# A two-layer decoder step: the token rows and the first fetched head of the expert layer are prepared earlier

## The chip, the cores and the metric

One core of a Trainium2 chip runs the whole step as one program. The metric is the time of one execution in microseconds on the device. Engines are named as in the profile: PE multiplies matrices, DVE is VectorE, ACT is ScalarE, POOL is GpSimd, SP issues most transfers.

## What is computed

One inference step of a decoder with two layers, for one prompt of 512 tokens and 8 sequences of 8 new tokens: 576 tokens of width 1024, all in float32. Layer 0 mixes tokens with a state-space scan and sliding-window attention, layer 1 with an RWKV scan. After each mixer comes an expert layer (PEER), and this is what the change concerns:

```python
def block_fn(xb):
    q = (xb @ w_q).reshape(blk, PEER_HEADS, 2, PEER_HALF)
    s = jnp.einsum('thcd,hcnd->thcn', q, sub_keys).astype(jnp.float32)
    ...
```

For each token and each of 8 heads, the query is scored against two sets of 128 keys. From each set the 16 best are kept, and of their 256 sums again the 16 best; each is one of 128 x 128 experts, and a softmax over the 16 sums gives the gates. An expert is one row u and one row v of width 1024: the layer adds gate x gelu(x . u) x v, summed over heads and chosen experts, to the token.

## The kernel before

`peer_experts` runs once for each layer; its tiles have the prefix `fg_` in layer 0 and `gg_` in layer 1. It handles the tokens in two ways at the same time.

**Dense tokens**: 256 of the prompt's tokens pass all 16384 experts, in 128 blocks of 128 experts (`NBLK`). For block b, SP loads 128 rows of U (`du`, `rows_u`, two buffers) and of V (`dv`, `rows_v`). PE turns the U rows (`turn_rows`, line 991), ACT copies them out (line 857), PE multiplies them with the tokens (`hidden`, line 1013), ACT takes the gelu (line 876), DVE multiplies with the dense gates (`product`, line 752), and PE multiplies with the V rows (`output`, line 1022). PE's order in the loop is turn_rows(b + 1), hidden(b), output(b - 1).

**Fetched tokens**: the other 320 (two tiles of 128 and one of 64, the last packed as two heads side by side) fetch only the experts chosen. A step n is one set of 128 rows: POOL gathers 128 rows of U (line 477) into one of 6 slots, and `LAG` = 20 steps later 128 rows of V (line 484) into 6 others. DVE makes the dot products with the token-order rows `px` (line 764) and adds the weighted V rows into `xacc` (line 782). There are `NSET` = 320 sets, in 20 units of 16. A U gather waits until the slot's dot six steps earlier is done, so the steps pace the gathers. `steps_of(b)` spreads the 340 steps over blocks `SB0` = 3 to 127, and DVE works in one order, block by block: product(b), then parts of the selection, then steps.

Ahead of the loop come two stages. In the **dense heads** PE makes queries and scores, head by head, for the dense tokens and the first half (c = 0) of the fetched tokens' scores, and DVE selects the dense tokens' experts (`dense_select`). In the **builds**, DVE makes two one-hot rows for each of the 256 dense tokens (lines 739 and 740, with a ring of 8 tokens), PE multiplies four tokens' one-hots at a time into a 128 x 128 gate plane (`build`, 64 of them, line 1004), and ACT copies them out: the gates of the first 32 blocks stay in `gates`, the others go through `late` (line 868) to a scratch tensor (SP, line 529). Between the builds PE makes the second half (c = 1) of the fetched tokens' scores, head j // 8 at builds j % 8 = 0, 2 and 5; the last are at build 61.

The selection for the fetched tokens (`sparse_part`) is cut into 16 parts for each head, placed in blocks by `parts_at`: head 0 in blocks 0 to 2, before the first step, the others ahead of their use. Part 8 needs an exponential from ACT (`gate`, line 836), and part 15 writes the indices (`idx`, line 732) for which POOL's gathers wait. POOL also waits until all scores are done (`scs_done`), as the gather slots lie on the weights and keys of the earlier stages.

The tile `late` lies on `px`. So `px` is written after the last build only: PE turns the tokens from `hT` in six half rows (line 991, out `fg_pt`, in `f_hT`), and ACT copies them to `px` (line 913) once the gate stores have left it. SP then copies the packed tile's half to the upper partitions (line 540) and goes on with du(2).

Of the kernel before, what the change touches and what calls it, by code (L numbers as in the profile page):

```python
# [13 lines left out]
P = 128  # L14
# [5 lines left out]
NS = NB * DS  # L20
# [283 lines left out]
NPART = 16  # L304
SB0 = 3
GATE0 = DTILES + 2
PX0 = GATE0 + NGB


def turn_batch(b):  # L310
    return DTILES if b == 0 else PX0 + 4 + 2 * b


def turns_done(b):
    return DTILES + 2 if b == 0 else DTILES + 2 + 2 * (GTILES + 1) + 2 * b

# [10 lines left out]
def parts_at():  # L327

    at, last = {}, -1
    for h in range(PH):  # L330
        if h == 0:
            lo, hi = 0, SB0 - 1
        else:
            hi = [b for b in range(NBLK) if first_set(h) - 10 in steps_of(b)][0]
            lo = max(last + 1, hi - NPART + 1)
        for p in range(NPART):
            at.setdefault(lo + (hi - lo + 1) * p // NPART, []).append((h, p))
        last = hi
    return at


# [4 lines left out]
def peer_experts(nc, name, layer, hT, w_q, sub_keys, u_rows, v_rows, u_tab, v_tab, x_dram, g_dram, ident, iota128, iota16,  # L346
# [9 lines left out]
    with Phase(nc, name) as ph:  # L356
# [44 lines left out]
        qTs = xacc[:, 2, 0:2 * STOK].rearrange("p (b t) -> p b t", b=2)  # L401
        late = px[:, 0:2, :].rearrange("p a d -> p (a d)")[:, 0:2 * NLATE * QI * TG].rearrange(
            "p (g q i t) -> p g q i t", g=2, q=NLATE, i=QI)
# [57 lines left out]
        with engines(nc) as block:  # L461
            @block.gpsimd
            def _(pool):
                for h in range(PH):
                    for a in range(2):
                        pool.wait_ge(hit_done, 2 * h + a + 1)
                        pool.tensor_tensor(hit[:, a, 0:2, :, :], hit[:, a, 0:2, :, :],
                                           bc(itopf[:, h % 2, 0:2, a, None, :], [P, 2, TOPK, TOPK]), ALU.mult
                                           ).then_inc(look_done, 1)
                pool.wait_ge(scs_done, 2 * PH)  # L470
                for n in range(NSET + LAG):
                    if n < NSET:
                        if n % TOPK == 0 and UNITS[n // TOPK][0] == 0:
                            pool.wait_ge(idx_done, UNITS[n // TOPK][1] + 1)
                        if n >= NSLOT:
                            pool.wait_ge(dot_done, n - NSLOT + 1)
                        pool.indirect_dma_start(  # L477
                            out=ug[:, n % NSLOT, :], out_offset=None, in_=u_rows,
                            in_offset=bass.IndirectOffsetOnAxis(ap=index(n), axis=0)).then_inc(u_in[n % NSLOT], 16)
                    if n >= LAG:  # L480
                        m = n - LAG
                        if m >= NSLOT:
                            pool.wait_ge(v_done, m - NSLOT + 1)
                        pool.indirect_dma_start(  # L484
                            out=vg[:, m % NSLOT, :], out_offset=None, in_=v_rows,
                            in_offset=bass.IndirectOffsetOnAxis(ap=index(m), axis=0)).then_inc(v_in[m % NSLOT], 16)

            @block.sync
            def _(sp):
# [35 lines left out]
                rows_u(0)  # L525
                rows_u(1)
                for g in range(NTG):
                    sp.wait_ge(ev_done, GATE0 + 2 * (g + 1))
                    sp.dma_start(g_dram[:, :, g, :], late[:, g % 2, :, :, :].rearrange("p q i t -> p q (i t)")
                                 ).then_inc(late_out[g % 2], 16)  # L530
# [7 lines left out]
                rows_v(1)  # L538
                sp.wait_ge(ev_done, PX0 + 6)
                sp.dma_start(px[NS:P, 2, :], px[0:NS, 2, :]).then_inc(px_high, 16)  # L540
                for b in range(NBLK):
# [26 lines left out]
            def _(dve):  # L568
# [116 lines left out]
                def sparse_part(h, p):  # L685
# [6 lines left out]
                    if p == 0:  # L692
                        if h == 0:
                            dve.wait_ge(ss_done, 2 * PH)
                        first_tops(nt, s)
# [39 lines left out]
                def one_hots():  # L735
                    for t in range(DTOK):
                        if t >= OHR and t % GB == 0:
                            dve.wait_ge(oh_used, (t - OHR) // GB + 1)
                        dve.tensor_scalar(ohj[:, t % OHR, :], iota128, selT[:, 1, t:t + 1], None, ALU.is_equal)
                        dve.tensor_scalar(ohi[:, t % OHR, :], iota128, selT[:, 0, t:t + 1],  # L740
                                          selT[:, 2, t:t + 1], ALU.is_equal, ALU.mult).then_inc(oh_made, 1)

                def product(b):
# [10 lines left out]
                def dot(g):  # L754
                    s, k = g // TOPK, g % TOPK
                    r, h = UNITS[s]
                    if g == first[r]:
                        dve.wait_ge(ev_done, PX0 + 6)
                        if r == 2:
                            dve.wait_ge(px_high, 16)  # L760
# [37 lines left out]
                dense_finish(PH - 1)  # L798
                dve.wait_ge(ev_done, DTILES)
                one_hots()  # L800
# [18 lines left out]
            def _(act):  # L819
# [58 lines left out]
                def sparse_gelu(s):  # L878
# [3 lines left out]
                    act.activation(ge[:, s % 2, :], act_in[:, s % 2, :], ACT.Gelu).then_inc(ge_done, 1)  # L882

                for h in range(PH):
                    dense_queries(h)
# [3 lines left out]
                    else:  # L889
                        sparse_scores(h - 1)  # L890
                        sparse_queries(h)
                        dense_scores(h)
                        gate(h - 1)
                sparse_scores(PH - 1)
                gate(PH - 1)
                for r in range(DTILES):
                    act.wait_ge(tr_done, r + 1)
                    act.activation(selT[:, :, r * P:(r + 1) * P], pt[:, r, 0:3, :], ACT.Copy).then_inc(ev_done, 1)
                turned_rows(0)
                for j in range(NGB):  # L900
# [3 lines left out]
                    if j % 8 == 5:  # L904
                        sparse_scores(PH + j // 8)
                for c in range(2):
                    act.wait_ge(late_out[c], 16 * NTG // 2)
                for r in range(3):
                    m = P if r < 2 else NS
                    for c in range(2):  # L910
                        k = 2 * r + c
                        act.wait_ge(tr_done, DTILES + 2 + k + 1)
                        act.activation(px[0:m, r, 512 * c:512 * c + 512].rearrange("p (k d) -> p k d", k=4),
                                       pt[0:m, (PX0 + k) % 2, :, :], ACT.Copy).then_inc(ev_done, 1)
                ready = {}
# [14 lines left out]
            def _(pe):  # L930
# [56 lines left out]
                def turn(n, m, srcs):  # L987
# [4 lines left out]
                    last.then_inc(tr_done, 1)  # L992

                def turn_rows(b):
                    pe.wait_ge(du_in[b % 2], 16 * (b // 2 + 1))
# [30 lines left out]
                for h in range(PH):  # L1026
# [5 lines left out]
                    else:  # L1032
                        sparse_scores(h - 1)
                        sparse_queries(h, (0, 1))
                        dense_scores(h)
                sparse_scores(PH - 1)
                pe.wait_ge(gate_done, PH)
                for r in range(DTILES):
                    turn(r, P, [sel[:, 3 + r, a, :, :].rearrange("p h k -> p (h k)") for a in range(3)])
                turn_rows(0)  # L1040
                for j in range(NGB):
# [6 lines left out]
                    build(j)  # L1048
                for r in range(3):
                    t0, m = COL_OF[SROWS[r]], TILES[SROWS[r]][1]  # L1050
                    for c in range(2):
                        turn(PX0 + 2 * r + c, m, [hT[:, 4 * c + k, t0:t0 + m] for k in range(4)])
                pe.wait_ge(ss_done, 2 * PH)
# [2498 lines left out]
```

## Time and profile before

| what | value |
|---|---|
| median of 3 runs | 5242.24 us (5238.84 to 5251.09) |
| the profiled execution | 5241.73 us, its span 5239.9 us |
| PE, DVE, ACT, POOL busy | 82%, 61%, 19%, 38% |
| DMA moved | 1126.71 MB, 215 GB/s in the mean |
| gathers (software queue) | 671.17 MB, other transfers 452.09 MB |
| block loop, layer 0 | first product 1184.36 us, last output at about 2407 us |
| block loop, layer 1 | first product 3983.42 us, last output at about 5208 us |
| one transfer of a block or a gather | 512 KB |

A share of busy time is a mean over stages with different limits. The table's 82% of PE and 215 GB/s come from stages in which one or the other is full, so the prediction reads each stage by itself. Each layer has the same stages; times below are those of layer 0 where nothing else is said.

### The profile page before, as it was taken

To read this page: it belongs to the slowest core of one execution; us is meant where nothing else is said; L and a number is where in the kernel's file an instruction comes from. 1 tells how busy PE (TensorE), PEld (TensorE's weight loads), DVE (VectorE), ACT (ScalarE), POOL (GpSimd) and SP (SyncE) were. 2 spreads that over 40 slices of the span, in tenths; PEclk is the share of its full clock that TensorE was granted. 3 is DMA by queue.
4 is the path that set the end of the run, shared out by engine and by line. 5 is a ranking of instruction groups with operands and counts; after the bars stand their busy time and mean duration, and the time that the engine had idled before them with its cause. 6 is when DMAs were issued, how large, how long until landed. Compare 5 with 4: busy or idle time off the path is not lost. (4 is left out here: it accounts for less than half of the span.)

```text
span 5239.9 us, 54881 instructions
## 1 busy us (share of the span) xinstructions
PE 4310.4 (82%) x19446; PEld 3114.5 (59%) x19446; DVE 3194.3 (61%) x7195; ACT 1020.2 (19%) x2112; POOL 1972.4 (38%) x1564
## 2 busy tenths in 40 slices
PE   6986678899888888886885999874889888888886
PEld 5464446676555555554564888763666555555554
DVE  1315621897887888774129333244597788888875
ACT  0113210152111111111113222100143111111111
POOL 0001410104666666661004333111002666666663
PEclk9987679999999999997797888756899999999998
DMA  2331022238999999995110000102326999999998
GB/s 92 89 75 33 2 92 73 71 111 324 409 409 409 409 409 405 408 392 183 42 61 9 1 1 1 19 27 70 105 73 223 408 409 409 409 408 408 407 406 311
DMA packets 461746, 1126.71 MB, mean 215 GB/s; under 512 B 71933, under 2 KB 211934, under 8 KB 461015
## 3 DMA queue, kind: packets, MB, share of 16 engines
q0 software_dynamic: 184320, 671.17, 32.3%
q1 hardware_dynamic: 277158, 452.09, 24.8%
q8 instruction: 154, 2.52, 0.2%
q14 instruction: 114, 0.93, 0.1%
HBM read 1071.34 MB, written 54.47 MB: 215 GB/s over the span
## 5 line engine op out<-in xcount | busy, mean ns | idle before, releaser
L477 POOL DMA_INDIRECT gg_rows<-in_peer_u,gg_idx x320 | 415.6, 1299 | 385.5 <-DVE gg_act_in L764 165.4
L477 POOL DMA_INDIRECT fg_rows<-in_peer_u,fg_idx x320 | 408.7, 1277 | 397.0 <-DVE fg_act_in L764 179.0
L1022 PE MATMUL gg_out<-gg_dv,gg_gl 128*128 128x512 f32 x1024 | 465.6, 598 | 33.8 <-DVE gg_gl L752 33.7
L1022 PE MATMUL fg_out<-fg_dv,fg_gl 128*128 128x512 f32 x1024 | 466.8, 599 | 29.6 <-DVE fg_gl L752 29.6
L1013 PE MATMUL fg_hid<-f_hT,fg_uT 128*128 128x256 f32 x2048 | 488.9, 394 | 0.0
L1013 PE MATMUL gg_hid<-g_hT,gg_uT 128*128 128x256 f32 x2048 | 487.8, 393 | 0.0
L782 DVE SCALAR_TENSOR_TENSOR fg_xacc<-fg_rows,fg_wgt,fg_xacc 128x1024 f32<-128x1024 f32 x320 | 411.5, 1286 | 118.5 <-DMA fg_rows<-in_peer_v,fg_idx 108.1
L782 DVE SCALAR_TENSOR_TENSOR gg_xacc<-gg_rows,gg_wgt,gg_xacc 128x1024 f32<-128x1024 f32 x320 | 411.5, 1286 | 115.4 <-DMA gg_rows<-in_peer_v,gg_idx 102.9
L764 DVE CUSTOM_DVE_ANT_0 gg_rows<-gg_rows,gg_px 128x1024 f32<-128x1024 f32 x320 | 391.0, 1224 | 84.7 <-DMA gg_rows<-in_peer_u,gg_idx 82.2
L764 DVE CUSTOM_DVE_ANT_0 fg_rows<-fg_rows,fg_px 128x1024 f32<-128x1024 f32 x320 | 391.1, 1225 | 83.0 <-DMA fg_rows<-in_peer_u,fg_idx 79.8
L484 POOL DMA_INDIRECT gg_rows<-in_peer_v,gg_idx x320 | 371.0, 1159 | 176.1 <-DVE gg_xacc L782 95.3
L1013 PEld LDWEIGHTS fg_hid<-f_hT,fg_uT 128*128 128x128 f32 x2048 | 399.1, 200 | 54.2 <-issue 0.5
L484 POOL DMA_INDIRECT fg_rows<-in_peer_v,fg_idx x320 | 363.4, 1136 | 179.0 <-DVE fg_xacc L782 102.1
L1013 PEld LDWEIGHTS gg_hid<-g_hT,gg_uT 128*128 128x128 f32 x2048 | 398.3, 200 | 53.9 <-issue 0.5
L1022 PEld LDWEIGHTS gg_out<-gg_dv,gg_gl 128*128 128x128 f32 x1024 | 193.5, 191 | 235.2 <-issue 230.1
L1022 PEld LDWEIGHTS fg_out<-fg_dv,fg_gl 128*128 128x128 f32 x1024 | 194.5, 192 | 230.7 <-issue 225.3
L991 PE MATMUL fg_pt<-top_cm,fg_du 128*128 128x128 f32 x1024 | 150.7, 295 | 141.7 <-DMA fg_du<-in_peer_u 141.5
L991 PE MATMUL gg_pt<-top_cm,gg_du 128*128 128x128 f32 x1024 | 150.4, 294 | 141.0 <-DMA gg_du<-in_peer_u 140.7
L991 PEld LDWEIGHTS fg_pt<-top_cm,fg_du 128*128 128x128 f32 x1024 | 123.9, 150 | 232.2 <-DMA fg_du<-in_peer_u 211.1
L991 PEld LDWEIGHTS gg_pt<-top_cm,gg_du 128*128 128x128 f32 x1024 | 123.5, 150 | 231.8 <-DMA gg_du<-in_peer_u 210.0
L857 ACT ACTIVATE gg_uT<-gg_pt 128x512 f32<-128x512 f32 x256 | 140.5, 594 | 571.6 <-PE gg_pt L991 571.5
L857 ACT ACTIVATE fg_uT<-fg_pt 128x512 f32<-128x512 f32 x256 | 140.5, 594 | 564.9 <-PE fg_pt L991 564.6
(621 smaller groups left out, 7161.1 us busy)
## 6 DMA issues: line engine op xcount, KB each, us to landing
fg_du<-in_peer_u SPq DMA_DIRECT2D x128, 512.0 KB, 9.0
fg_dv<-in_peer_v SPq DMA_DIRECT2D x128, 512.0 KB, 6.8
gg_du<-in_peer_u SPq DMA_DIRECT2D x128, 512.0 KB, 9.0
gg_dv<-in_peer_v SPq DMA_DIRECT2D x128, 512.0 KB, 6.8
scratch_gates<-fg_px SPq DMA_DIRECT2D x32, 384.0 KB, 3.0
fg_gates<-scratch_gates SPq DMA_DIRECT2D x24, 512.0 KB, 9.1
scratch_gates<-gg_px SPq DMA_DIRECT2D x32, 384.0 KB, 3.0
gg_gates<-scratch_gates SPq DMA_DIRECT2D x24, 512.0 KB, 9.0
```

The source lines that it names most:

```text
L477: pool.indirect_dma_start(out=ug[:, n % NSLOT, :], out_offset=None, in_=u_rows, in_offset=bass.IndirectOffsetOnAxis(ap=index(n), axis=0)). ...
L484: pool.indirect_dma_start(out=vg[:, m % NSLOT, :], out_offset=None, in_=v_rows, in_offset=bass.IndirectOffsetOnAxis(ap=index(m), axis=0)). ...
L764: dve.tensor_tensor_reduce(out=ug[:, g % NSLOT, :], in0=ug[:, g % NSLOT, :], in1=px[:, r, :], scale=1.0, scalar=0.0, op0=ALU.mult, op1=ALU ...
L782: dve.scalar_tensor_tensor(xacc[:, r, :], vg[:, g % NSLOT, :], wgt[:, s % 2, k:k + 1], xacc[:, r, :], ALU.mult, ALU.add).then_inc(v_done, 1)
L857: act.activation(uT[:, b % 2, 4 * c:4 * c + 4, :], pt[:, n % 2, :, :], ACT.Copy).then_inc(ev_done, 1)
L991: last = pe.transpose(pt[0:m, n % 2, k, :], src, ident[:, :])
L1013: last = pe.matmul(hid[:, b % 2, 0:DTOK], uT[:, b % 2, k, :], hT[:, k, STOK:NTOK], start=(k == 0), stop=(k == KD - 1))
L1022: last = pe.matmul(out[:, r, 512 * c:512 * c + 512], gl[:, b % 2, r * P:(r + 1) * P], dv[:, b % 2, 512 * c:512 * c + 512], start=(b == 0), ...
```

## The change

- The six half rows of `px` are turned and copied in the dense heads 1 to 6, one in each, behind that head's dense scores. SP's copy to the upper partitions follows them, ahead of the gate stores.
- `late` lies on two of the slots for V rows, `rows[10:12]`. ACT no longer waits for the gate stores; POOL waits for them before the fifth V gather (m = 4), which is the first to write there.
- Head 0's 16 parts are run by DVE between the one-hots, one after every twelfth token from token 32 to 212; ACT takes their exponential at build 31. A part 0 now waits for its own head's scores only.
- `SB0` is 0: the 340 steps are spread over blocks 0 to 127.
- The numbers by which PE and ACT count their turned groups change accordingly.

```diff
-SB0 = 3
-GATE0 = DTILES + 2
-PX0 = GATE0 + NGB
+SB0 = 0
+SEL0 = 6
+ROW0 = SEL0 + DTILES
+GATE0 = ROW0 + 2
 
 
 def turn_batch(b):
-    return DTILES if b == 0 else PX0 + 4 + 2 * b
+    return ROW0 if b == 0 else GATE0 + NGB - 2 + 2 * b
 
 
 def turns_done(b):
-    return DTILES + 2 if b == 0 else DTILES + 2 + 2 * (GTILES + 1) + 2 * b
+    return ROW0 + 2 + 2 * b
 
 
...
-        if h == 0:
-            lo, hi = 0, SB0 - 1
-        else:
+        if h:
             hi = [b for b in range(NBLK) if first_set(h) - 10 in steps_of(b)][0]
             lo = max(last + 1, hi - NPART + 1)
-        for p in range(NPART):
-            at.setdefault(lo + (hi - lo + 1) * p // NPART, []).append((h, p))
-        last = hi
+            for p in range(NPART):
+                at.setdefault(lo + (hi - lo + 1) * p // NPART, []).append((h, p))
+            last = hi
     return at
+
+
+def part_token(t):
+
+    p = (t - 32) // 12
+    return p if t >= 32 and t % 12 == 8 and p < NPART else None
...
-        late = px[:, 0:2, :].rearrange("p a d -> p (a d)")[:, 0:2 * NLATE * QI * TG].rearrange(
+        late = rows[:, 10:12, :].rearrange("p a d -> p (a d)")[:, 0:2 * NLATE * QI * TG].rearrange(
...
+                        if m == 4:
+                            for c in range(2):
+                                pool.wait_ge(late_out[c], 16 * NTG // 2)
...
                 rows_u(0)
                 rows_u(1)
+                sp.wait_ge(ev_done, SEL0)
+                sp.dma_start(px[NS:P, 2, :], px[0:NS, 2, :]).then_inc(px_high, 16)
                 for g in range(NTG):
                     sp.wait_ge(ev_done, GATE0 + 2 * (g + 1))
                     sp.dma_start(g_dram[:, :, g, :], late[:, g % 2, :, :, :].rearrange("p q i t -> p q (i t)")
...
                 rows_v(1)
-                sp.wait_ge(ev_done, PX0 + 6)
-                sp.dma_start(px[NS:P, 2, :], px[0:NS, 2, :]).then_inc(px_high, 16)
...
                     if p == 0:
-                        if h == 0:
-                            dve.wait_ge(ss_done, 2 * PH)
+                        dve.wait_ge(ss_done, PH + h + 1)
                         first_tops(nt, s)
...
                         dve.tensor_scalar(ohj[:, t % OHR, :], iota128, selT[:, 1, t:t + 1], None, ALU.is_equal)
                         dve.tensor_scalar(ohi[:, t % OHR, :], iota128, selT[:, 0, t:t + 1],
                                           selT[:, 2, t:t + 1], ALU.is_equal, ALU.mult).then_inc(oh_made, 1)
+                        if part_token(t) is not None:
+                            sparse_part(0, part_token(t))
...
                     if g == first[r]:
-                        dve.wait_ge(ev_done, PX0 + 6)
+                        dve.wait_ge(ev_done, SEL0)
...
-                dve.wait_ge(ev_done, DTILES)
+                dve.wait_ge(ev_done, SEL0 + DTILES)
                 one_hots()
...
+                def half_row(n):
+                    r, c, m = n // 2, n % 2, P if n < 4 else NS
+                    act.wait_ge(tr_done, n + 1)
+                    act.activation(px[0:m, r, 512 * c:512 * c + 512].rearrange("p (k d) -> p k d", k=4),
+                                   pt[0:m, n % 2, :, :], ACT.Copy).then_inc(ev_done, 1)
...
                         gate(h - 1)
+                        if h <= SEL0:
+                            half_row(h - 1)
...
                 for j in range(NGB):
@@ -903,15 +920,8 @@
                         sparse_queries(PH + j // 8)
                     if j % 8 == 5:
                         sparse_scores(PH + j // 8)
-                for c in range(2):
-                    act.wait_ge(late_out[c], 16 * NTG // 2)
-                for r in range(3):
-                    m = P if r < 2 else NS
-                    for c in range(2):
-                        k = 2 * r + c
-                        act.wait_ge(tr_done, DTILES + 2 + k + 1)
-                        act.activation(px[0:m, r, 512 * c:512 * c + 512].rearrange("p (k d) -> p k d", k=4),
-                                       pt[0:m, (PX0 + k) % 2, :, :], ACT.Copy).then_inc(ev_done, 1)
+                    if j == 31:
+                        gate(PH)
...
+                def half_row(n):
+                    r, c = n // 2, n % 2
+                    t0, m = COL_OF[SROWS[r]], TILES[SROWS[r]][1]
+                    turn(n, m, [hT[:, 4 * c + k, t0:t0 + m] for k in range(4)])
...
                         dense_scores(h)
+                        if h <= SEL0:
+                            half_row(h - 1)
...
-                    turn(r, P, [sel[:, 3 + r, a, :, :].rearrange("p h k -> p (h k)") for a in range(3)])
+                    turn(SEL0 + r, P, [sel[:, 3 + r, a, :, :].rearrange("p h k -> p (h k)") for a in range(3)])
...
                     build(j)
-                for r in range(3):
-                    t0, m = COL_OF[SROWS[r]], TILES[SROWS[r]][1]
-                    for c in range(2):
-                        turn(PX0 + 2 * r + c, m, [hT[:, 4 * c + k, t0:t0 + m] for k in range(4)])
```

## Rows read from the trace of the kernel before

**Rows 1.** The page, part 2: GB/s in 40 slices of 131 us.
```profile
GB/s 92 89 75 33 2 92 73 71 111 324 409 409 409 409 409 405 408 392 183 42 61 9 1 1 1 19 27 70 105 73 223 408 409 409 409 408 408 407 406 311
```

**Rows 2.** Windows: length, busy PE, PEld, DVE, ACT, POOL (count), PEclk, DMA, GB/s.
```profile
1065.00:1155.00 90.00, 87.87 (x520) 70.30 (x519) 88.59 (x388) 55.95 (x116) 0.00 (x0) 1.00 0.37 107
1175.00:1180.00 5.00, 5.00 (x25) 3.94 (x24) 0.00 (x0) 2.97 (x5) 0.00 (x0) 0.50 1.01 302
1190.00:1195.00 5.00, 5.00 (x21) 2.94 (x21) 4.62 (x30) 2.79 (x5) 0.00 (x0) 1.00 0.07 10
1400.00:1500.00 100.00, 83.05 (x314) 56.39 (x314) 84.39 (x175) 14.15 (x31) 66.98 (x56) 0.94 1.03 409
```

**Rows 3.** PE's timeline: start, length, line, operation, count, [idle before, releaser].
```profile
1174.55 3.71 PE L991 MATMUL fg_pt<-top_cm,f_hT 128*128 128x128 f32 x16 [3.35 <-ACT fg_px L913]
...
1185.64 1.10 PE L991 MATMUL fg_pt<-top_cm,fg_du 128*128 128x128 f32 x8 [1.79 <-DMA fg_du<-in_peer_u]
...
1193.47 1.04 PE L991 MATMUL fg_pt<-top_cm,fg_du 128*128 128x128 f32 x8
...
1201.23 1.04 PE L991 MATMUL fg_pt<-top_cm,fg_du 128*128 128x128 f32 x8
...
1219.29 1.09 PE L991 MATMUL fg_pt<-top_cm,fg_du 128*128 128x128 f32 x8 [2.38 <-DMA fg_du<-in_peer_u]
```

**Rows 4.** DVE's timeline, head 0's selection: first and last row of each stretch.
```profile
1184.70 0.87 DVE L574 MAX8 fg_top<-fg_s_sp 128x8 f32<-128x128 f32 x4
...
1190.40 0.40 DVE L605 MAX8 fg_best<-fg_cand 128x8 f32<-128x88 f32 x2
...
1191.18 0.08 DVE L610 MATCH_VALUE_LOAD fg_pos<-fg_best,fg_cand 128x8 f32 x1
...
1195.34 0.19 DVE L641 TENSOR_TENSOR fg_rank<-fg_partf,fg_base 128x32 f32<-128x32 f32 x1
...
1198.82 1.29 DVE L644 TENSOR_TENSOR fg_hit<-fg_rank,top_cm 128x512 f32<-128x512 f32 x2
...
1203.52 0.19 DVE L732 TENSOR_TENSOR fg_idx<-fg_sel 128x32 uint32<-128x32 f32 x1
```

**Rows 5.** DVE's timeline: the first and the last of 512 one-hots.
```profile
1047.96 0.29 DVE L739 TENSOR_SCALAR fg_dv<-top_cm,fg_selT 128x128 f32<-128x128 f32 x1 [2.16 <-ACT fg_selT L898]
...
1168.02 0.34 DVE L740 TENSOR_SCALAR fg_dv<-top_cm,fg_selT 128x128 f32<-128x128 f32 x1
```

**Rows 6.** Timelines of ACT and DVE: dense head 7's scores copied, then taken.
```profile
1025.99 0.60 ACT L831 ACTIVATE fg_xacc<-fg_out 128x512 f32<-128x512 f32 x1 [0.45 <-PE fg_out L961]
...
1028.69 0.87 DVE L574 MAX8 fg_top<-fg_xacc 128x8 f32<-128x128 f32 x4
```

**Rows 7.** POOL's timeline: the second U gather of layer 0.
```profile
1206.05 0.94 POOL L477 DMA_INDIRECT fg_rows<-in_peer_u,fg_idx  x1 [0.30 <-issue]
```

**Rows 8.** Line 634 in 1260 to 2330 us: ns min/median/max, starts, forms.
```profile
L634 DVE TENSOR_SCALAR fg_base<-fg_rank x6: 188/228/441, 1390.1 to 2095.8; 128x32 f32<-128x32 f32 x3, 128x48 f32<-128x48 f32 x3
```

**Rows 9.** SP's timeline at the start of the loop.
```profile
1173.61 0.59 SPq L502 DMA_DIRECT2D fg_dv<-in_peer_v  x1
...
1179.47 1.34 SPq L497 DMA_DIRECT2D fg_du<-in_peer_u  x2
```

**Rows 10.** The page, part 6: KB each, median us from issue to landing.
```profile
fg_du<-in_peer_u SPq DMA_DIRECT2D x128, 512.0 KB, 9.0
```

**Rows 11.** DVE's timeline: products of blocks 1 and 11, layers 0 and 1.
```profile
1190.84 0.43 DVE L752 TENSOR_TENSOR fg_gl<-fg_gl,fg_gates 128x256 f32<-128x256 f32 x1
...
1271.30 0.42 DVE L752 TENSOR_TENSOR fg_gl<-fg_gl,fg_gates 128x256 f32<-128x256 f32 x1 [1.36 <-ACT fg_gl L876]
...
3989.89 0.42 DVE L752 TENSOR_TENSOR gg_gl<-gg_gl,gg_gates 128x256 f32<-128x256 f32 x1
...
4070.86 0.43 DVE L752 TENSOR_TENSOR gg_gl<-gg_gl,gg_gates 128x256 f32<-128x256 f32 x1 [1.37 <-ACT gg_gl L876]
```

More of the change, by code:

```diff
@@ L896, in _ @@
                 for r in range(DTILES):
-                    act.wait_ge(tr_done, r + 1)
+                    act.wait_ge(tr_done, SEL0 + r + 1)
                     act.activation(selT[:, :, r * P:(r + 1) * P], pt[:, r, 0:3, :], ACT.Copy).then_inc(ev_done, 1)
```

## The prediction

> **What bounds the kernel now.** I read the page's slices first, then windows of busy time by stage, then timelines where two stages meet. In the slices [rows 1] two long plateaus stand at 405 to 409 GB/s: the block loops of the two expert layers, 1176 to 2407 us for the first. Everything else moves far less. Within the plateau [rows 2] the DMA is full while PE has 17 and VectorE (DVE) 16 of 100 us to spare, so there a block costs its bytes: one 512 KB transfer is 524288 B / 409 GB/s = 1.28 us, and a block needs two for the dense rows, and one U and one V row set for each step.
>
> Two stretches ahead of the plateau have other bounds. While the one-hots are made, DVE is busy 88.59 of 90 us and the DMA moves 107 GB/s [rows 2]: DVE sets the end. In the first blocks of the loop PE is the bound: du transposes of two successive blocks start 7.76 us apart [rows 3], and DMA falls to 10 GB/s in 1190 to 1195 [rows 2], because nothing can be fetched until head 0's selection has written its indices at 1203.7 [rows 4]. These idle microseconds of a DMA that is the bound later are what the change can win. The price is paid on DVE, in the stretch where DVE is the bound.
>
> **The change, part by part, for one layer.** I follow one clock: the end of the one-hots (1168.4 now [rows 5]) moves by what is added ahead of it, and the loop is then counted from there.
>
> *(a) Half rows in the dense heads.* PE gets six groups of four transposes; eight take 1.04 us [rows 3], so four take 0.52 and six 3.1. Head 7's scores are copied at 1025.99 + 0.60 = 1026.6, and DVE takes them at 1028.69 [rows 6]: 2.1 us of slack, built up over the heads in which the half rows come. 3.1 - 2.1 = **+1.0 us** (0 to 1.5). The six ScalarE copies fall between its waits for PE; without that cover they would come into the same slack. SP's new wait for the six half rows stands ahead of the 32 gate stores and all dense rows, but it ends before head 7's scores (1026), with the first one-hot at 1048 [rows 5, 6], so it costs nothing, and the px copy (256 KB) moves to a time with a free DMA.
>
> *(b) Head 0's sixteen parts between the one-hots.* On DVE they now take 1184.70 to 1190.80, 1191.18 to 1195.53 and 1198.82 to 1203.71 [rows 4]: 6.1 + 4.35 + 4.9 = 15.3 us. DVE is idle 1.41 of 90 us there [rows 2], which is 1.9 over the 120 us of this stage [rows 5]; the parts can fill it, as PE catches up during a part. So 15.3 - 1.9 = **+13.4 us** (up to 15.9, with nothing filled and 0.6 for the extra seams). The new wait for the second scores of head 0 (build 5) stands ahead of token 32's part; everything of the one-hots queues behind it, but the copy is made about when build 6 ends, before DVE may pass token 31. ScalarE's wait for the offsets at build 31 has the gate copies behind it; ScalarE is busy only 56 of 90 us [rows 2]. Both cost nothing. In the loop the parts' removal from blocks 0 to 2 wins nothing by itself, since PE sets those blocks.
>
> *(c) Gathers beside the last one-hots.* GpSimd (POOL) may start when the last scores are done (build 61), some 4 us before the end; six gathers at 1.24 us apart [rows 7] take 7.4 us, beside at most 16 tokens or 32 instructions. No row shows a one-hot beside a gather; the nearest is another tensor_scalar of DVE in the saturated loop: 188 ns at least, 228 in the middle, 441 at most [rows 8]. 32 x 0.040 = **+1.3 us** (0, as the shortest show, to 32 x 0.253 = 8.1).
>
> *(d) The seam.* Now PE turns px at the seam and waits 3.35 us for ScalarE, which waits for the gate stores; these turns and SP's wait for them go, so block 0's hidden matmuls start some 7 us earlier (3.35 + 3.71 for the sixteen matmuls [rows 3]). But block 1's follow PE's turn of du(2), which SP issues behind dv(1). Now du(2) is issued at 1179.47, after the px copy [rows 9], and PE gets it at 1185.64 [rows 3]. After: dv(1) is issued at 1173.61 for 0.59 us [rows 9], so du(2) goes at 1174.2. With no gathers in flight it would take the same 6.2 us, to 1180.4; behind everything queued (two gate stores, dv(0), x, dv(1), itself and eight gathers, some 13 transfers of 1.28 us from 1171) it lands at 1188. I take the loop's median, 9.0 us [rows 10], as the loop has gathers beside it too: 1183.2, 2.4 us earlier than now. Against it: between block 0's hidden matmuls and 1183 PE is then idle for several us. After the 3.35 us of idle now, the granted clock reads 0.50 in 1175 to 1180 [rows 2, 3], its 1.2 GHz level; five microseconds at half speed are 2.5 us of work lost. So block 1's product is **+0.1 us** against now, relative to the end of the one-hots (-5.3 with early data and a full clock, +4.9 with data at 1188). Most of what the removed px turns free is taken by the wait that stands behind them.
>
> *(e) Steps from block 0.* The plateau begins at step 21, now in block 11 and afterwards in block 8 (21 = 8 x 340/125 = 8 x 340/128, rounded down). From block 1's product to block 11's it is now 1271.30 - 1190.84 = 80.5 us, in the second layer 4070.86 - 3989.89 = 81.0 [rows 11]. After: seven blocks at 7.76, 54.3 us, as U fetches alone ask for 4.66 transfers, 6.0 us a block. **-26.4 us** in the mean.
>
> *(f) The plateau.* Steps and their bytes are the same, but three more dense blocks fall behind step 21: 3 x 2 x 1.28 = **+7.7 us** (9.4 if a third of a block comes into the tail that PE sets).
>
> The other edits have one answer: late gates in rows[10:12] are the same writes, and POOL's wait at the fifth V gather comes after 24 U gathers, long after the last gate store, so it holds up nothing; Exp and Gelu tables are loaded once less in block 1, where ScalarE waits for PE.
>
> Sum: 1.0 + 13.4 + 1.3 + 0.1 - 26.4 + 7.7 = -2.9 us a layer, -5.8 for two. The profiled execution took 5241.73 us (span 5239.9, 1.8 around it), within 0.5 of the median 5242.24. 5241.7 - 5.8 = **5236 us**.
>
> **The rivals.**
>
> *Data comes early at the seam.* If the gathers started at build 61 are mostly through when du(2) is queued, it lands at 1180.4, and if the clock stays up, (d) is -5.3. For it: DMA has 300 GB/s free at that time [rows 2]. Against it: eight gathers are 4 MB, 10 us of full DMA. -8.3 a layer: 5225 us.
>
> *Gathers and du collide in the first blocks* (slower). When the first burst of gathers ran, PE waited 2.38 us for a du load, at 1219.29 [rows 3]. If this repeats in the seven blocks counted at 7.76 us, each costs about 2.5. For it: du loads are issued only when a buffer is turned, and gathers now fill both sides of them. Against it: the later U-only blocks now show no such wait. It makes the kernel slower from 1.2 blocks a layer on, and by over 0.2% from 3.3; with five, +12.5 a layer: 5261 us.
>
> *Gathers do not start before the loop.* The last scores are only 4 us old when the one-hots end; if POOL gets nothing out by then, the burst lies wholly on du(2), up to 4 us later: -5.8 + 2 x 4, 5244 us. The rows speak against it, as a gather took 0.94 us while DVE was selecting [rows 4, 7].
>
> The Trainium skill, SBUF (State Buffer), section "Who interferes with whom", makes this rival a rule: DVE's tensor_scalar may take a port pair that GpSimd needs to write a gather's descriptors, and the loser blocks for a whole instruction. The one-hots are such instructions, back to back, unlike the selection. By it the time would be the 5244 of this rival, and no row of this trace has a gather beside one-hots.
>
> Another page bears on the seam: the Trainium skill, DMA: Bandwidth & Descriptors, section "Queues, rings and completion order", says that each DMA engine takes turns between the queues it has work for. By it du(2) would not stand behind all eight gathers, but would still share with as many bytes as come ahead of it in its own queue, which puts the landing between my two ends.
>
> **How the numbers follow.** Forecast (5231 to 5248) 0.45; early data (5225) 0.23; collisions (5250 to 5261) 0.17; late gathers (5244) 0.15. A measurement of this kernel tells about 0.2%, 10.5 us, from no change, so faster means under 5231: the early-data case and a little of the forecast's edge where (b) and (c) come at their low ends, 0.29. Slower is over 5252: most of the collisions and a little of (c)'s far end, 0.17. The same: 0.54. The range for 8 in 10 goes from 5222 (early data with (c) at zero) to 5256 (about half of the seven blocks colliding, or (c) at two thirds of its end with (d) at its end).
>
> **What would show it.** The last one-hot 15 to 16 us later than now; no px turns at the seam, six groups of four among the dense heads; POOL's first gather before the last one-hot, and DVE's first dot in block 0; PE waiting for du(2) at a low clock; products of blocks 1 to 8 at 7.76; the 409 GB/s plateau from block 8 on, as long as now plus 7.7. I am wrong in (b) if the one-hot stage grows by under 11 or over 17 us, in (d) if block 1's product lies more than 5 us from now, and in (e) if blocks 1 to 8 take longer than 57 us.

## The result, and the profile after

The change made the kernel slightly slower: 5258.55 us (median of 10 runs, 5250.39 to 5268.53) against 5243.65 us before (10 runs, 5230.26 to 5251.09), a ratio of 1.0033 [1.0022, 1.0043]; the medians differ by 14.9 us. The forecast was 5236 us in a range of 5222 to 5256. The profiled execution took 5260.64 us, its span 5258.8.

The start of the expert layers differs from run to run by some microseconds for reasons ahead of the change: in this profile layer 0 starts 4.1 us later than in that of before, of which 0.6 belong to the change. So I measure each layer by itself, from its first one-hot to the last product of its loop: 1352.9 and 1354.4 us before, 1362.2 and 1362.6 after, **+9.3 and +8.2 us**. Of every variant below these two lengths are given too. They come from one execution each, and the two layers of one variant lie up to 5 us apart.

Page of after, part 2, GB/s in 40 slices of 131 us, against [rows 1]:

```profile
GB/s 91 89 75 32 2 90 72 75 90 320 409 409 409 409 408 408 407 396 187 42 61 8 1 1 1 21 29 66 107 69 215 408 409 409 409 409 409 406 408 303
```

The two plateaus are as flat and as high as before. What changed lies in the slices where they begin, so the next views are of those.

After, DVE's one-hots of line 746 (ns min/median/max, first and last start), layers 0 and 1, against [rows 5]; then line 747, ahead of the first gather and beside the gathers:

```profile
L746 DVE TENSOR_SCALAR fg_dv<-top_cm,fg_selT x256: 270/279/323, 1052.1 to 1185.4; 128x128 f32<-128x128 f32 x128
L746 DVE TENSOR_SCALAR gg_dv<-top_cm,gg_selT x256: 271/278/370, 3857.9 to 3991.2; 128x128 f32<-128x128 f32 x128
...
L747 DVE TENSOR_SCALAR fg_dv<-top_cm,fg_selT x229: 330/339/345, 1059.9 to 1179.6; 128x128 f32<-128x128 f32 x115
...
L747 DVE TENSOR_SCALAR fg_dv<-top_cm,fg_selT x9: 327/337/512, 1181.9 to 1185.6; 128x128 f32<-128x128 f32 x9
```

The stage took 133.3 and 133.4 us, 120.3 and 120.1 before: +13.0 and +13.3. Beside the gathers a one-hot of line 747 took 337 ns in the middle, without them 339; one took 512. "After the last one-hot" below means after the start of line 746's last one (1185.4 here, 1168.28 before; the row shown as the last in [rows 5] has two more one-hots behind it).

After, windows of the same stage and of the plateau (columns as in [rows 2]):

```profile
1065.00:1155.00 90.00, 84.82 (x450) 64.15 (x449) 89.09 (x408) 49.60 (x103) 0.00 (x0) 0.98 0.33 96
...
1400.00:1500.00 100.00, 89.64 (x355) 60.17 (x354) 86.64 (x177) 16.37 (x35) 66.84 (x56) 0.98 1.03 409
```

DVE is still full in the first (89.09 of 90 us), the DMA in the second.

After, POOL's timeline (start, length, line, operation, [idle, releaser]), against [rows 7]:

```profile
1182.08 1.22 POOL L482 DMA_INDIRECT fg_rows<-in_peer_u,fg_idx  x1 [133.34 <-PE fg_out L994]
1183.61 0.94 POOL L482 DMA_INDIRECT fg_rows<-in_peer_u,fg_idx  x1 [0.30 <-issue]
...
1196.48 1.68 POOL L482 DMA_INDIRECT fg_rows<-in_peer_u,fg_idx  x1 [6.83 <-DVE fg_act_in L773]
```

The first gather starts 3.3 us ahead of the last one-hot, and the next follow at once. After, PE's timeline at the seam, against [rows 3]:

```profile
1186.34 0.60 PE L1001 MATMUL fg_pt<-top_cm,fg_du 128*128 128x128 f32 x4
1187.68 0.66 PE L1001 MATMUL fg_pt<-top_cm,fg_du 128*128 128x128 f32 x4 [0.74 <-ACT fg_rows L877]
1188.17 3.62 PE L1028 MATMUL fg_hid<-f_hT,fg_uT 128*128 128x256 f32 x16
1209.57 1.97 PE L1001 MATMUL fg_pt<-top_cm,fg_du 128*128 128x128 f32 x8 [17.78 <-DMA fg_du<-in_peer_u]
1211.33 5.25 PE L1028 MATMUL fg_hid<-f_hT,fg_uT 128*128 128x256 f32 x16
1216.41 3.60 PE L1037 MATMUL fg_out<-fg_dv,fg_gl 128*128 128x512 f32 x8
1219.85 1.04 PE L1001 MATMUL fg_pt<-top_cm,fg_du 128*128 128x128 f32 x8
1227.61 1.04 PE L1001 MATMUL fg_pt<-top_cm,fg_du 128*128 128x128 f32 x8
```

This is where the time went. Block 0's hidden matmuls start without the wait for px, and then PE stands still for **17.78 us** for du(2). When it resumes, the eight turns take 1.97 us instead of 1.04 and the sixteen hidden matmuls 5.25 instead of 3.62: 0.93 + 1.63 = 2.6 us lost at a low clock. After that the blocks run at 7.76 us.

After, SP's timeline, against [rows 9], and windows of the seam (columns as in [rows 2]):

```profile
1188.21 0.71 SPq L510 DMA_DIRECT2D fg_dv<-in_peer_v  x1
1189.05 2.85 SPq L547 DMA_DIRECT2D fg_xacc<-scratch_xs  x3
1191.94 0.70 SPq L510 DMA_DIRECT2D fg_dv<-in_peer_v  x1
1192.68 1.78 SPq L505 DMA_DIRECT2D fg_du<-in_peer_u  x2
```

```profile
1182.00:1188.00 6.00, 5.11 (x31) 3.78 (x31) 4.87 (x18) 4.28 (x10) 4.70 (x5) 1.00 0.80 236
1188.00:1192.00 4.00, 3.79 (x20) 3.03 (x17) 0.00 (x0) 2.11 (x4) 1.35 (x2) 1.00 1.03 331
1192.00:1196.00 4.00, 0.00 (x0) 0.00 (x0) 3.67 (x16) 0.21 (x1) 0.00 (x0) 0.77 1.05 404
1196.00:1200.00 4.00, 0.00 (x0) 0.00 (x0) 1.35 (x4) 0.00 (x0) 2.62 (x2) 0.50 1.08 387
1200.00:1204.00 4.00, 0.00 (x0) 0.00 (x0) 0.00 (x0) 0.00 (x0) 0.00 (x0) 0.50 1.01 205
1204.00:1208.00 4.00, 0.00 (x0) 0.00 (x0) 0.00 (x0) 0.00 (x0) 0.00 (x0) 0.50 1.03 403
1208.00:1212.00 4.00, 2.43 (x10) 2.34 (x11) 0.00 (x0) 1.02 (x2) 0.00 (x0) 0.50 0.29 117
1212.00:1220.00 8.00, 8.00 (x25) 5.26 (x25) 2.94 (x20) 0.56 (x2) 0.00 (x0) 0.84 0.00 0
```

du(2) and du(3) are issued together at 1192.68, and du(2) is there at 1209.57, **16.9 us** later. Nearly all that time the DMA is busy (share 1.0 or more up to 1208), but not always fast: 205 GB/s in 1200 to 1204. Then, with PE at work again, the DMA stands still from 1212 to 1220.

What SP had queued ahead of du(2) was slowed as well. DMA view of after, 1189 to 1195 (the two queues with packets, MB and share), then one of SP's gate stores in 1188 to 1196 (KB, us to landing):

```profile
q0 software_dynamic: 504, 1.85, 82.5%
q1 hardware_dynamic: 644, 0.33, 18.0%
...
scratch_gates<-fg_rows SPq DMA_DIRECT2D x1, 384.0 KB, 10.0
```

The gathers (q0) moved 1.85 MB in packets of 3.7 KB on average, SP's queue (q1) 0.33 MB in packets of 0.5 KB. The last gate store took 10.0 us, where the median of all of them is 3.0 (page of after, part 6); the V rows, x and du(2) were issued behind it.

### The profile page after: what moved, and what is told of

Its sections match the earlier page's. It is cut to its first block and busy times, and to the rows that moved or that the text cites. A ratio compares the mean times of both kernels' runs of the same rounds, so it can differ in the third digit from the quotient of the medians.

```text
span 5258.8 us, 54887 instructions
## 1 busy us (share of the span) xinstructions
PE 4314.9 (82%) x19446; PEld 3114.8 (59%) x19446; DVE 3192.9 (61%) x7195; ACT 1015.7 (19%) x2108; POOL 1949.3 (37%) x1564
```

## The experiments

My theory after the result: du(2) lands late because the burst of gathers shares the DMA with it, and PE has nothing else to do. Rivals: the x loads and V rows ahead of du(2) in SP's queue cost as much; the steps from block 0 are themselves a loss; the parts between the one-hots cost more than the blocks give back. Each ratio is to runs of the kernel before made for the same set of variants (their medians go from 5232.76 to 5243.65 us), so times of different sets are not compared directly.

**No gathers ahead of du(2).**

```diff
+                pool.wait_ge(du_in[0], 32)      # ahead of the first U gather
```

> The changed kernel, but POOL also waits for du(2) before its first gather, so no gather shares the DMA with the loads at the seam. Theory (the gathers crowd out du(2)): du(2) lands some 6 us after its issue instead of 17, PE's wait for it falls from 17.8 to under 7 us; the first dots then wait for their rows and DVE takes product(1) behind them, near 14 us after product(0) instead of 24.7. Some 10 us less a layer than the changed kernel, ratio to before near 0.9995. Rival (the two du loads are slow by themselves): du(2) still lands 15 us or more after its issue, and the late gathers come on top: ratio 1.005 or more.

5243.64 us, ratio 1.0021 [1.0006, 1.0037]; layers 1353.1 and 1356.3. PE's timeline of this kernel:

```profile
1201.21 1.97 PE L1002 MATMUL fg_pt<-top_cm,fg_du 128*128 128x128 f32 x8 [8.77 <-DMA fg_du<-in_peer_u]
```

du(2) was issued at 1192.01, so it took 9.2 us instead of 16.9: the gathers cost 7.7 us. PE's wait halved to 8.77, though I had expected under 7. The gate stores land in 3.0 us again (median of the three in 1182 to 1205). So the gathers are about half of the wait; the other half is du(2)'s own transfer with what SP has queued ahead of it. Block 1's product comes 23.7 and 22.9 us after the last one-hot, 8 us earlier than in the changed kernel (16.8 us after block 0's, where I had expected 14), and the layers are 9.1 and 6.3 us shorter, about as long as before: by these lengths the gathers' part of the wait is most of what the changed kernel lost. By the whole times less is won back: the ratio leaves some 11 us against the kernel before, 3.1 to 19.4.

**du(2) ahead of the gate stores.**

```diff
+                rows_u(2)                       # ahead of the gate stores
...
-                    if b + 2 < NBLK:
+                    if 1 <= b and b + 2 < NBLK:
```

> The changed kernel, but SP issues du(2) ahead of the gate stores (its buffer is free from the first turn on), so it lies there when the loop begins; du(3) keeps its place. Theory: product(1) comes 6 us after product(0) instead of 24.7; the next wait is for du(3), which comes behind the same gathers, so product(2) comes some 11 us earlier than in the changed kernel: ratio near 0.999. Rival (the loop is bound by its bytes from the start, and what is loaded earlier is only loaded in another order): ratio stays at 1.003.

5240.9 us, ratio 1.000 [0.9983, 1.0018]; layers 1352.0 and 1354.4. Block 1's product comes 11.9 us after the last one-hot (31.6 in the changed kernel), and then the next du load is late:

```profile
1206.00 1.97 PE L1002 MATMUL fg_pt<-top_cm,fg_du 128*128 128x128 f32 x8 [6.83 <-DMA fg_du<-in_peer_u]
```

Of the 20 us won at block 1, 7.9 are left at block 2 (I had expected 11). One load taken out of the burst's way removes the whole loss, and the wait moves to the next load.

**Staging without the rest.** The parts go back to blocks 0 to 2 and the steps start from 3; the half rows, `late` and the order of SP stay changed.

```diff
-SB0 = 0
+SB0 = 3
...
-                        if part_token(t) is not None:
-                            sparse_part(0, part_token(t))
```

> One part of the change alone: the half rows in the dense heads and the gates staged in the row ring, while head 0's parts are back in blocks 0 to 2 and steps begin in block 3. Theory: with no gathers at the seam du(2) lands 6 us after an issue that is 5 us earlier, so product(1) lies 3 to 5 us earlier against the last one-hot than in the kernel before, and the loop keeps this: ratio 0.998 to 0.9995. Rival (the seam is slow without gathers too): product(1) as in the changed kernel, some 9 us later than before, ratio above 1.002.

5238.25 us, ratio 1.0001 [0.9985, 1.0017]; layers 1352.6 and 1352.8. PE's timeline:

```profile
1174.60 3.62 PE L1026 MATMUL fg_hid<-f_hT,fg_uT 128*128 128x256 f32 x16
...
1186.73 1.97 PE L999 MATMUL fg_pt<-top_cm,fg_du 128*128 128x128 f32 x8 [8.51 <-DMA fg_du<-in_peer_u]
```

I had expected block 1's product 3 to 5 us earlier; it came 0.8 and 0.5 earlier (21.7 and 21.9 for 22.6 and 22.4 us after the last one-hot). With no gather anywhere near, du(2) issued at 1177.77 landed 9.0 us later, not 6.2 as in [rows 3, 9]. It was issued 3.1 us behind dv(0), where the kernel before issues it 8.4 us behind; that more of the V rows and x is then still ahead of it explains the longer time, but was not tried by itself. Taking the px turns off the seam gives nothing by itself.

**The x loads later,** with du(2) early: in one go behind block 2, or one each behind blocks 2, 5 and 8.

```diff
-                for r, i in enumerate(SROWS):   # ahead of dv(1)
...
-                    sp.dma_start(xacc[0:m, r, :], x_dram[t0:t0 + m, :]).then_inc(x_in[r], 16)
...
+                    if b in (2, 5, 8):          # first variant: all three at b == 2
...
+                        sp.dma_start(xacc[0:m, r, :], x_dram[t0:t0 + m, :]).then_inc(x_in[r], 16)
```

> du(2) ahead of the gate stores as in the run before, and the three x loads (2.5 transfers, not used before block 7) moved behind block 2's loads. Theory: du(3) now has two and a half transfers less ahead of it and lands near 12 us after the last one-hot, so that PE waits for nothing long: products 1 to 8 near 7.8 us apart, some 17 us less a layer than the changed kernel, ratio 0.996 to 0.9975. Rival (bytes only): 1.003, as the same bytes are moved later.

> The changed kernel with du(2) ahead of the gate stores and one x load each behind blocks 2, 5 and 8, so that no burst of x stands ahead of a du load. Theory (the loss is PE's waits for du loads in the first blocks): product(1) 12 us after the last one-hot, the next ones near 7.8 us apart without the 16 us gap that the x burst left before block 4, so product(8) near 69 us after the last one-hot (86.6 in the changed kernel, product(11) 103.0 in the one before); first one-hot to last product 1343 to 1347 us a layer (before 1353 and 1354, changed 1362): ratio 0.996 to 0.998. Rival (the plateau gives it back): last product no earlier than with the x burst, 1351 us.

Together: 5231.34 us, 0.9992 [0.9975, 1.001], layers 1351.5 and 1351.0, with PE waiting 7.03 us for a du load behind the x burst; it shortens a layer by 11 us against the changed kernel, where I had expected 17. Spread: 5228.04 us, 0.9987 [0.9972, 1.0002], layers 1347.7 and 1347.0, just short of the 0.998 and 1347 expected. PE's timelines of the first and of the second:

```profile
1225.55 1.97 PE L1003 MATMUL fg_pt<-top_cm,fg_du 128*128 128x128 f32 x8 [7.03 <-DMA fg_du<-in_peer_u]
```

```profile
1196.24 3.70 PE L1040 MATMUL fg_out<-fg_dv,fg_gl 128*128 128x512 f32 x8 [3.05 <-DMA fg_dv<-in_peer_v]
```

Spread, the layers are 15 us shorter than in the changed kernel and 5 to 7 shorter than before. With no x ahead of it du(3) comes earlier: block 2's product lies 22.2 us after the last one-hot in both, 31.6 with du(2) early alone. The x loads are thus a second part of the queue at the seam. Block 8's product came at 72.7 and 74.2 us after the last one-hot (I had expected 69), as PE now waits 3.05 us for V rows, among others.

**The same two edits on the kernel before,** to see whose merit that is.

> The kernel before with the same two edits of SP's order and nothing of the change. Theory: its seam has no gathers and PE waits only 1.8 us for du(2) there, so the edits are worth 1 to 3 us a layer: ratio 0.9985 to 1.0, and the last run's lead over it is what head 0's early selection with steps from block 0 is worth. Rival (the SP order is the whole gain): the same 1343 to 1347 us a layer as the run before.

5231.06 us, 0.9998 [0.9982, 1.0015]; layers 1352.3 and 1352.3. The edits alone are worth 0.6 and 2.1 us a layer. By the lengths of the layers the other 5 belong to the change, once its seam is cleared; the whole times do not show that, as the two medians lie only 3.0 us apart and the intervals overlap.

**Steps from block 3, all else as changed.**

```diff
-SB0 = 0
+SB0 = 3
```

> The changed kernel with the steps spread over blocks 3 to 127 again (SB0 = 3), while head 0 is still selected between the one-hots: six gathers at the seam, but no dots in blocks 0 to 2. Theory: du(2) lands two transfers earlier, 12 to 15 us after its issue, and product(1) near 28 us after the last one-hot; the plateau then begins at block 11 instead of 8, so most of the 26 us that steps from block 0 win is lost: 1375 to 1385 us a layer from first one-hot to last product, ratio 1.008 to 1.012. Rival (steps from block 0 win nothing, as the bytes are the same): 1362 us, as in the changed kernel.

5275.51 us, 1.0088 [1.0062, 1.0113]; layers 1368.9 and 1370.8 (I had expected 1375 to 1385).

```profile
1206.57 1.97 PE L1001 MATMUL fg_pt<-top_cm,fg_du 128*128 128x128 f32 x8 [14.28 <-DMA fg_du<-in_peer_u]
```

So the steps from block 0 are no loss: without them a layer is 6.7 and 8.2 us longer, though PE's wait at the seam is shorter. The price of the parts stays, and a burst of only six gathers still costs a wait of 14.28 us.

**du(3) early too,** beside du(2) and the spread x loads; **the second scores earlier,** so that the gathers are through before the seam; and that one with the early loads. The edit to the scores, for ACT (PE's is the same):

```diff
-                    if j % 8 == 2:
-                        sparse_queries(PH + j // 8)
+                    if j % 6 == 2 and j < 48:
+                        sparse_queries(PH + j // 6)
```

> As the first of these runs, and PE also turns block 1's U rows ahead of the builds, so that du(3) too is loaded ahead of the gate stores. Theory: the loop starts with blocks 0 and 1 turned and du(2), du(3) there; the one-hot stage begins about 1 to 2 us later, hidden(0) starts 1 us earlier, and product(2) comes within 20 us of the last one-hot: 1 to 3 us less a layer than the first of these runs. Rival (dv(0) is what PE waits for next): no difference from it.

> The changed kernel with the second half of the scores made every sixth build instead of every eighth, so that the last are done at build 46 instead of 61 and POOL may gather as soon as head 0's indices are written, some 20 us before the last one-hot. SP's order is as in the changed kernel. Theory (the six gathers at the seam cost du(2) their share of the DMA; without gathers it lands 15 us after the last one-hot, with six 21, with eight 24): six gathers are through before the seam, two remain, so du(2) lands 17 to 18 us after the last one-hot and product(1) near 24.5 instead of 31.5; first one-hot to last product 1354 to 1357 us a layer (changed 1362), ratio 0.9995 to 1.0015. Rival (it is not the gathers but what SP has queued): du(2) still 24 us after the last one-hot, 1362 us.

> The same earlier scores on top of du(2) ahead of the gate stores and x loads behind blocks 2, 5 and 8. Theory: with six gathers gone from the seam dv(0) and du(3) land early too, products come 7.8 us apart from product(1) on, product(8) near 67 us after the last one-hot instead of 73 to 74; 1341 to 1345 us a layer against 1353 and 1354 before: ratio 0.9955 to 0.9975. Rival (the denser PE work makes the one-hot stage longer by what the seam wins): one-hot stage over 137 us, 1347 us a layer.

> The same earlier scores with both du(2) and du(3) ahead of the gate stores. Theory: as the run before within 2 us a layer, since du(3) no longer stands behind gathers in either; product(2) near 18 us after the last one-hot. Rival (dv(0) is still late, as it was in the run with both du loads ahead): product(2) at 22 us or later.

| variant | us | ratio | layers | one-hots, layers 0 and 1 |
|---|---|---|---|---|
| du(2), du(3) early, x spread | 5224.79 | 0.9987 [0.9971, 1.0003] | 1348.1, 1348.8 | 134.0, 133.9 |
| scores earlier | 5248.69 | 1.0006 [0.9989, 1.0022] | 1357.1, 1351.9 | 138.0, 136.0 |
| scores earlier, du(2) early, x spread | 5236.42 | 0.9992 [0.9979, 1.0006] | 1349.1, 1350.2 | 136.8, 135.8 |
| scores earlier, du(2), du(3) early, x spread | 5232.16 | 0.9988 [0.9973, 1.0002] | 1349.4, 1353.9 | 136.8, 136.4 |

With du(3) early, block 2's product comes at 24.3 us, but V rows of block 0 are late instead, and nothing is won over du(2) alone with x spread. With the scores earlier, du(2) lands 15.5 us after the last one-hot (24.2 in the changed kernel), as with no gathers at all: the gathers are out of the way. But they now run beside more gate stores (two issued in 1168 to 1179 took 10.6 and 9.4 us to land), and ACT waits for those, then DVE for PE (timelines of ACT and DVE):

```profile
1179.85 0.86 ACT L877 ACTIVATE fg_rows<-fg_pt 128x384 f32<-128x384 f32 x1 [6.19 <-DMA scratch_gates<-fg_rows]
...
1182.87 0.29 DVE L746 TENSOR_SCALAR fg_dv<-top_cm,fg_selT 128x128 f32<-128x128 f32 x1 [4.76 <-PE fg_pt L1019]
```

The one-hots take 4.7 and 2.6 us more, over half and a quarter of the 8.4 and 9.6 us by which block 1's product gains on the last one-hot. With the early loads on top I had expected 1341 to 1345 us a layer; 1349.1 and 1350.2 is what the rival said, the longer one-hot stage. With du(3) as well, block 2's product comes at 17.8 us, as expected, but the layers are no shorter. No variant is shown to be faster than the kernel before: the best three lie at 0.9987 to 0.9988 with intervals that just reach over 1. Whether the change can be made a gain stays open.

## Why the prediction was wrong

Per layer, in us, layers 0 and 1:

| term | forecast | measured |
|---|---|---|
| (a) half rows in the dense heads | +1.0 | +0.6 |
| (b) and (c) parts, gathers beside one-hots | +14.7 | +13.0, +13.3 |
| (d) block 1's product against the last one-hot | +0.1 | **+9.1, +8.9** |
| (e) from there to the plateau | -26.4 | -25.5, -26.0 |
| (f) the plateau | +7.7 | **+12.7, +12.0** |
| sum | -2.9 | +9.9, +8.8 |

**(a), (b), (c).** (a) is read from the last transposes of line 938 (948 in the changed kernel) to the first one-hot, 120.9 us for 120.3. DVE pays for the parts what was said, less 1.4 to 1.7. The gathers beside the one-hots cost under 0.5 us a layer, near the low end of what was allowed. The rival "gathers do not start before the loop" falls with POOL's timeline. The Trainium skill, SBUF — State Buffer, section "Who interferes with whom", says that DVE's tensor_scalar can contend with GpSimd, whose descriptor writing needs the shared port pair, and that whoever issues first keeps the pair for a whole instruction while the other blocks. The trace shows little of it for these forms: the median of a line-747 one-hot is 337 ns beside gathers and 339 away from them, one in each layer took longer (512 and 540 ns), and the first three gathers took 1.22, 0.94 and 1.06 us, where one beside the selection took 0.94 [rows 7].

**(d) is the step that failed,** in "I take the loop's median, 9.0 us [rows 10], as the loop has gathers beside it too". du(2) was issued 7.3 us after the last one-hot, where 5.9 was counted, and it took 16.9 us, not 9.0. The runs give the parts: 9.0 and 9.2 us with no gather near, 16.9 behind eight. So my 9.0 was the price without gathers, and the loop's median only happens to have the same value. My low end of 6.2 was not to be had (it belonged to a load issued 5 us later against the last one-hot). My high end was too low in bytes and in rate. It counted 13 transfers at the plateau's 1.28 us, 16.6 us from 1171, but those it names come to 15 (1.5 for the two gate stores, 2.5 for x), and du(3), issued with du(2), is a 16th. And the DMA moved 8.80 MB in 1182 to 1210 at a mean of 314 GB/s (346 in 1188 to 1208, at a share of 1.04), not 409 (DMA view of after, that window: its summary, its two queues with packets, MB and share, and the landing times of issues, KB each and median us):

```profile
DMA packets 4447, 8.80 MB, mean 314 GB/s; under 512 B 287, under 2 KB 2591, under 8 KB 4445
q1 hardware_dynamic: 3293, 4.58, 52.4%
q0 software_dynamic: 1152, 4.19, 42.7%
...
fg_du<-in_peer_u SPq DMA_DIRECT2D x2, 512.0 KB, 16.8
```

The gathers' queue moved 4.19 MB, eight transfers of 512 KB, and SP's as much again. The half of (d) that was right: the matmuls of block 0 do start earlier, PE waits for du(2), and it comes back at the 1.2 GHz level, which cost 2.6 us where 2.5 was counted. "Most of what the removed px turns free is taken by the wait that stands behind them" was all of it and nine microseconds more.

The Trainium skill, DMA: Bandwidth & Descriptors, section "Queues, rings and completion order", has the engines take turns between queues, from which I put the landing between my two ends. It landed beyond the upper one; that the two queues share is borne out by the run with the gathers held, 9.2 for 16.9 us, and by 1204 to 1208, when du loads and gathers were both in flight: the gathers' queue moved 0.83 MB and SP's 0.78.

**(e)** came out as worked: seven blocks took 55.0 us for 54.3, with one wait for a du load, of 0.32 us. The rival "gathers and du collide in the first blocks" had the right collision in the wrong place: it was all in one wait, ahead of those blocks.

**(f) was mis-sized** by 4 to 5 us. I took it that the same step count means the same bytes left. The counts of gathers issued up to the product where the plateau starts (after at block 8, then before at block 11):

```profile
L482 POOL DMA_INDIRECT fg_rows<-in_peer_u,fg_idx x26: 937/942/1682, 1182.1 to 1272.0; - x26
...
L492 POOL DMA_INDIRECT fg_rows<-in_peer_v,fg_idx x5: 937/941/1057, 1255.2 to 1270.8; - x5
```

```profile
L477 POOL DMA_INDIRECT fg_rows<-in_peer_u,fg_idx x27: 933/940/1682, 1204.6 to 1271.1; - x27
...
L484 POOL DMA_INDIRECT fg_rows<-in_peer_v,fg_idx x6: 937/940/1557, 1254.6 to 1269.8; - x6
```

Two fewer gathers were out, so with the 6 loads of three dense blocks 8 transfers of 1.28 us fall behind it, 10.2 us. The bytes agree: from there to the last product of layer 0 the DMA moved 460.11 MB, before 455.68 (DMA views of after, 1272.05 to 2414.3, and of before, 1271.30 to 2400.9); the 4.43 MB more are 8.4 transfers, 10.8 us at 409 GB/s. The last 1 to 2 us were not traced to a row. The windows of the seam show where fetching stopped (0 GB/s from 1212 to 1220), but no run isolates why two gathers fewer were out.

The miss follows: 9.0 from (d), 5.0 from (f) and 0.9 from (e), less 2.1 from (a) to (c), are 12.8 us in layer 0 (11.7 in layer 1) on top of the forecast -2.9. Two layers make +18.7 by the traces; the medians say +14.9, and the ratio's interval reaches from 11.5 to 22.5. Without (d) the other terms come to +0.8 and -0.1: even with nothing lost at the seam, the blocks would have given back only what the parts cost.

## What to carry to other kernels

When work that starts a burst of transfers is moved ahead, list what the next engine needs from the same DMA just then, and get that load out before the burst: du(2) ahead of the gate stores took away the whole loss. A landing time from another place in the loop is no price for a load behind a burst; count the bytes in flight, and allow a rate below the steady one. Taking a wait off an engine gains little if the transfer behind it is only issued earlier, with more still queued ahead of it: it was 6.2 us from issue to landing behind the wait, and 9.0 without it.

## What the runs showed of the hardware

- A fully busy DMA (share 1.01) moved 205 GB/s in 1200 to 1204 and 403 in the next 4 us, with POOL issuing nothing in either; in the plateau the same share stands for 409. It needs no gathers: in the kernel before, with the first one still to come, a share of 1.03 moved 235 GB/s in 1178 to 1184. What makes the difference was not tried.
- Gate stores (384 KB, in packets of 0.5 KB) are slow beside gathers: 9.4 to 10.6 us from issue to landing, 3.0 in the median of all. ACT stood 6.19 us for one when the gathers came earlier.
- 17.78 us of idle PE end at the 1.2 GHz level (PEclk 0.50 from 1196 to 1212), and so do 6.83, 8.51 and 14.28 us in other variants: the eight turns take 1.97 us behind each of them, for 1.04, and the sixteen hidden matmuls after them 5.25, 5.21, 4.58 and 5.24, for 3.62. Such a wait cost its length and 1.9 to 2.6 us more.
